# Two more of eight strip pairs by seven block products in an fp32 two-layer decoder trunk on one NeuronCore

## The chip, the cores and the metric

The kernel runs on one core of one Trainium2 chip. A core has a matrix engine (TensorE, PE in the profile), a vector engine (VectorE, DVE), a scalar engine (ScalarE, ACT), GpSimd (POOL), a synchronising engine that issues transfers here (SyncE, SP) and 16 DMA engines. Each engine works through its own queue in order and waits on semaphores for the others. The metric is the device time of one execution in microseconds, the median of the runs; lower is better.

## The reference

Two layers of a decoder on 256 tokens of width 2048, all in fp32. Each layer is a mixer and then an MLP with squared ReLU, each followed by a layer norm of `ALPHA * x + f(x)`. The change touches the MLP alone:

```python
def squared_relu_mlp(x, w1, w2):     # w1: 2048 x 8192, w2: 8192 x 2048
    h = jax.nn.relu(x @ w1)
    return (h * h) @ w2

for layer in range(DEPTH):           # DEPTH = 2
    ...
    x = layer_norm(ALPHA * x + mix, ln_mix_g[layer], ln_mix_b[layer])
    x = layer_norm(ALPHA * x + squared_relu_mlp(x, mlp_w1[layer], mlp_w2[layer]), ...)
```

## The kernel before

**Numbers.** Every fp32 operand of a product is split into two fp32r parts: hi is a copy made by ACT, lo is the difference that DVE makes from it. One block product is then three matmuls (`three_products`: x_hi w_hi, x_hi w_lo, x_lo w_hi), each of a 128x128 stationary tile and 512 columns.

**The MLP.** The 8192 hidden columns are worked off as eight pairs of 512-column blocks (`PAIRED`). For each pair there is an up half (x @ w1, 16 K-strips of 128, that is eight strip pairs, the *units* u = 0..7) and a down half (16 chunks of w2). The first pair is worked plainly. The six later pairs of each MLP run through `pair_step`, 12 passes in the whole kernel; `turn` counts them. For PE a pass is 8 units and then 16 down chunks (`down`, 12 matmuls each).

**Units.** `UNITS` gives the kind of each unit. A unit is a 256x256 piece of x (2 token tiles by 2 K-strips) times a 256x1024 piece of w1 (2 by 2 blocks of 128x512). An O unit takes eight block products, as two `wide_chunk`s of 12 matmuls. An S unit takes seven (a Winograd form of Strassen's product): `plain_products`, three products with weights as loaded and 9 matmuls, and `summed_products`, four products with sums of weights and 12 matmuls. The sums of x it needs are made once per MLP (`sums_of_x`); the sums of weights are made in every pass by DVE (`weight_sums`). The products of all S units gather in PSUM banks of their own and are joined at the end of the up half (`join_products`, `complete`), turned in 32x32 blocks (`blocks_turned`) and moved through a transfer of 16 pieces (`move_hidden`, an *exchange*; two of them per pass), squared (`squared`), split (`hidden_hi`, `hidden_lo`) and used by the down half.

**The weights' way.** SP loads 1 MB per unit or two down chunks into one of four raw places (`raw_unit`), when the place is free, which is told by the count of splits that DVE has finished (`s_lo`). ACT splits off hi into a place of a ring (`NRING` places of 1024 columns), when PE has finished with that place's last user (`RING_PRIOR`, the planner `ring_plan` gives it); DVE makes lo beside it; PE multiplies. An O unit needs two places, an S unit two for the 1536 plain columns and two for the 2048 summed ones, a down chunk one.

**DVE's order in `pair_step`** is written out by hand: the splits of the units, their sums, two additions to the residual (`add_down`, L1517) for the pair before, one square and two splits of the hidden rows, then the down half's splits. PE's first S unit waits until the fourth `add_down` has emptied its PSUM banks. In the profile, L1919 is a split of 1024 columns on DVE, L1926 that of the plain weights (1536), L1933 that of the summed weights (2048), L1947 and L1951 make sums, L2021 joins products; on ACT L790, L796 and L804 are the same three splits and L839 a copy of one product; L1017 to L1019 are the three matmuls.

Of the kernel before, what the change touches and what calls it, by code (L numbers as in the profile page):

```python
# [26 lines left out]
F32 = mybir.dt.float32  # L27
# [7 lines left out]
P = 128  # L35
S = 256
# [51 lines left out]
UNITS = "OSOSOSSO"  # L88
KT_PAIR = (0, 4, 1, 5, 2, 6, 7, 3)
# [5 lines left out]
NRING = 6  # L95
WIDE_BANKS = (2, 0)
S_A21_A22, S_A21_LESS_A11, S_2, S_4 = range(4)
T_1, T_3, T_2, T_4 = range(4)


def ring_plan():
    slot, prior, users, at = {}, {}, {}, 0
    for turn in range(2):
        for k in range(PAIR_CHUNKS):
            width = 2 if k < DOWN and k // 2 in SUMMED else 1
            if k == DOWN + 8:
                at += 2
# [9 lines left out]
JOIN = DOWN + 10  # L117
FIRST_SLOT = {k: k % NSPL if k < JOIN else k - JOIN for k in range(PAIR_CHUNKS)}
FIRST_PRIOR = {k: k - NSPL if k < JOIN else (k - 2, k - 2, k - 6, k - 6, None, None)[k - JOIN] for k in range(PAIR_CHUNKS)}
# [67 lines left out]
def build(nc, x, positions, ev_w_in, ev_conv_w, ev_conv_b, ev_gate_a_w, ev_gate_a_b, ev_gate_x_w,  # L187
# [12 lines left out]
    with ExitStack() as ctx:  # L200
# [14 lines left out]
        with nc.sbuf_tensor("rg", [P, 6, 4, S], F32) as rg:  # L215
            pass
        w_more = [sb(name, [P, NRING - NSPL, CK, CN], F32R) for name in ("w_more_hi", "w_more_lo")]
        more_sums = sb("more_sums", [P, 2, 4, S])
# [5 lines left out]
        late = sb("late", [P, 2048])  # L224
# [9 lines left out]
        sp_k = sb("sp_k", [P, 4, FT_RNN])  # L234

# [77 lines left out]
        s_wsum = sem("weight_sums_made")  # L313
        s_prod, s_copied, s_final = sem("products_joined"), sem("first_product_copied"), sem("pair_completed")
# [37 lines left out]
        def _(sp):  # L352
# [21 lines left out]
            def mlp(layer, b0):  # L374
# [114 lines left out]
        def _(act):  # L489
# [279 lines left out]
            def mlp(n, b0):  # L769
# [22 lines left out]
                def plain_hi(blk, u):  # L792
# [4 lines left out]
                                         ACT.Copy).then_inc(s_hi, 1)  # L797
# [1444 lines left out]
```

## Time and profile before

| | |
|---|---|
| median of 3 runs | 2122.17 us (2120.60 to 2123.29) |
| the profiled execution | 2122.97 us, its span 2121.2 us |
| PE busy | 2098.9 us, 99% |
| PE loading stationary tiles (PEld) | 1751.8 us, 83% |
| DVE busy | 1596.4 us, 75% |
| ACT busy | 1055.1 us, 50% |
| granted TensorE clock | 0.999 |
| transfers | 426.18 MB, mean 201 GB/s |

PE's matmuls are pipelined, so their durations overlap and its busy share says only that it is seldom idle; what a matmul costs is the distance from one start to the next. The same holds for DVE and ACT on a small scale: an instruction starts before the one in front is shown as ended. A time in brackets behind a row is the idle time of the engine before it and who ended it.

### The profile page before, as it was taken

The numbers are of one execution on the slowest core, as the hardware profiler recorded it, in microseconds if no ns is written. First come the engines' busy times: TensorE is split into PE (matmuls) and PEld (weight loads), VectorE is DVE, ScalarE is ACT, GpSimd is POOL, SyncE is SP. The second block draws the span as 40 slices with busy tenths as digits, with TensorE's granted clock in tenths as the row PEclk, the third lists the DMA queues.
The fourth block names the chain that finished last, engine by engine and source line by source line (L and its number), as shares of the span: only waits on it lengthen the run. The fifth ranks groups of instructions, "written<-read, shape, count | busy, mean of one in ns | idle before, by whom it ended". The sixth has DMA issues, their size and how long they took to land.

```text
span 2121.2 us, 26630 instructions
## 1 busy us (share of the span) xinstructions
PE 2098.9 (99%) x9860; PEld 1751.8 (83%) x9860; DVE 1596.4 (75%) x1623; ACT 1055.1 (50%) x1196; POOL 25.6 (1%) x38
## 2 busy tenths in 40 slices
PE   9999999999999999999999999999999999999998
PEld 7888887888888888888888888888888888888886
DVE  6766666859788788696687767577686977978876
ACT  5445656435445354453645544555354554544543
POOL 2000000000000000000000000000000000000001
PEclk9999999999999999999999999999999999999999
DMA  9554564666566566666464555554666655656563
GB/s 286 180 177 159 173 244 161 216 217 220 180 213 220 198 209 209 227 227 238 159 220 158 182 177 177 174 185 161 230 203 228 212 195 198 236 196 214 204 228 149
DMA packets 216122, 426.18 MB, mean 201 GB/s; under 512 B 14993, under 2 KB 50049, under 8 KB 215025
## 3 DMA queue, kind: packets, MB, share of 16 engines
q1 hardware_dynamic: 214208, 415.75, 58.1%
q0 software_dynamic: 1840, 9.44, 1.3%
q8 instruction: 48, 0.79, 0.2%
q14 instruction: 26, 0.21, 0.0%
HBM read 406.26 MB, written 2.10 MB: 193 GB/s over the span
## 4 chain that ended last, share of the span: by engine, by line
PE 87%; DVE 3%; SPq 3%; DMA 3%; issue 2%; ACT 1%; POOL 0%; DVEq 0%; POOLq 0%
PE ps L1017 18%; PE ps L1019 17%; PE ps L1018 17%; PE ps L929 10%; PE ps L955 6%; PE ps L957 5%; PE ps L956 5%; PE ps L933 5%; SPq L379 3%; DMA raw<-in_mlp_w 1%; DMA raw<-in_ev_w_in 1%; PE ps L1130 0%; DVE res L1517 0%; DVE w_lo L1926 0%; DVE late L1951 0%
## 5 line engine op out<-in xcount | busy, mean ns | idle before, releaser
L790 ACT ACTIVATE w_hi<-raw 128x1024 fp32r<-128x1024 f32 x284 | 294.9, 1058 | 317.8 <-PE ps L1019 312.6
L1422 DVE TENSOR_TENSOR w_lo<-raw,w_hi 128x1024 fp32r<-128x1024 f32 x264 | 319.6, 1219 | 127.9 <-ACT w_hi L498 127.1
L1919 DVE TENSOR_TENSOR w_lo<-raw,w_hi 128x1024 fp32r<-128x1024 f32 x284 | 342.5, 1219 | 88.9 <-ACT w_hi L790 88.7
L498 ACT ACTIVATE w_hi<-raw 128x1024 fp32r<-128x1024 f32 x256 | 267.5, 1056 | 170.4 <-PE ps L957 113.8
L1017 PE MATMUL ps<-w_hi,yT 128*128 128x512 f32 x812 | 316.3, 390 | 0.0
L1019 PE MATMUL ps<-w_hi,yT 128*128 128x512 f32 x812 | 316.0, 389 | 0.0
L1018 PE MATMUL ps<-w_lo,yT 128*128 128x512 f32 x812 | 315.9, 389 | 0.0
L929 PE MATMUL ps<-xT,w_hi 128*128 128x512 f32 x1016 | 259.0, 396 | 2.1 <-DVE xT L1467 1.0
L929 PEld LDWEIGHTS ps<-xT,w_hi 128*128 128x128 f32 x1016 | 183.1, 188 | 36.7 <-issue 1.5
L1017 PE MATMUL ps<-w_hi,xT 128*128 128x512 f32 x524 | 204.8, 391 | 2.8 <-DVE res L1517 2.4
L1018 PE MATMUL ps<-w_lo,xT 128*128 128x512 f32 x524 | 203.9, 389 | 0.0
L1019 PE MATMUL ps<-w_hi,xT 128*128 128x512 f32 x524 | 203.9, 389 | 0.0
L790 ACT ACTIVATE w_more_hi<-raw 128x1024 fp32r<-128x1024 f32 x100 | 104.3, 1057 | 153.9 <-PE ps L1019 153.9
L1017 PEld LDWEIGHTS ps<-w_hi,yT 128*128 128x128 f32 x812 | 152.4, 188 | 32.0 <-DVE w_lo L1919 0.3
L1019 PEld LDWEIGHTS ps<-w_hi,yT 128*128 128x128 f32 x812 | 152.4, 188 | 31.8
L1018 PEld LDWEIGHTS ps<-w_lo,yT 128*128 128x128 f32 x812 | 152.4, 188 | 31.3
L1919 DVE TENSOR_TENSOR w_more_lo<-raw,w_more_hi 128x1024 fp32r<-128x1024 f32 x100 | 118.8, 1220 | 70.8 <-ACT w_more_hi L790 70.8
L1017 PE MATMUL ps<-w_more_hi,yT 128*128 128x512 f32 x412 | 161.0, 391 | 0.0
L1018 PE MATMUL ps<-w_more_lo,yT 128*128 128x512 f32 x412 | 160.3, 389 | 0.0
L1019 PE MATMUL ps<-w_more_hi,yT 128*128 128x512 f32 x412 | 160.3, 389 | 0.0
L933 PEld LDWEIGHTS ps<-xT,w_lo 128*128 128x128 f32 x1016 | 136.0, 190 | 9.5 <-issue 0.7
L933 PE MATMUL ps<-xT,w_lo 128*128 128x256 f32 x1016 | 142.6, 284 | 0.9 <-DVE w_lo L1422 0.9
(273 smaller groups left out, 3248.2 us busy)
## 6 DMA issues: line engine op xcount, KB each, us to landing
raw<-in_mlp_w SPq DMA_DIRECT2D x256, 1024.0 KB, 5.2
raw<-in_od_w_in SPq DMA_DIRECT2D x48, 1024.0 KB, 5.1
raw<-in_ev_w_in SPq DMA_DIRECT2D x36, 1024.0 KB, 5.1
raw<-in_ev_w_out SPq DMA_DIRECT2D x16, 1024.0 KB, 5.1
raw<-in_od_w_out SPq DMA_DIRECT2D x16, 1024.0 KB, 5.1
ks<-cross SPq DMA_DIRECT2D x256, 32.0 KB, 1.9
ks<-qs SPq DMA_DIRECT2D x256, 32.0 KB, 1.9
raw<-in_ev_w_in SPq DMA_DIRECT2D x8, 512.0 KB, 8.8
```

The lines of the kernel that those rows point to most:

```text
L498: nc.scalar.activation(flat(w_hi[:, k % NSPL]), flat(raw[:, k % NRAW]), ACT.Copy).then_inc(s_hi, 1)
L790: nc.scalar.activation(slot_part(0, slot, 2), flat(raw[:, k % NRAW]), ACT.Copy).then_inc(s_hi, 1)
L929: return nc.tensor.matmul(ps[:, f], w_hi[:, k % NSPL, i, f * P:f * P + P], both, start=k == 0 and i == 0, stop=k == BLK - 1 and i == CK - 1)
L933: return nc.tensor.matmul(ps[:, f, S:2 * S], w_lo[:, k % NSPL, i, f * P:f * P + P], xT[:, CK * k + i, 0], start=False, stop=False)
L955: nc.tensor.matmul(bank, src[:, kt + i, 0, toks], hi, start=(start and i == 0), stop=False)
L956: nc.tensor.matmul(bank, src[:, kt + i, 0, toks], lo, start=False, stop=False)
L957: ins = nc.tensor.matmul(bank, src[:, kt + i, 1, toks], hi, start=False, stop=(stop and i == CK - 1))
L1017: nc.tensor.matmul(out, act[0], hi, start=start, stop=False)
L1018: nc.tensor.matmul(out, act[0], lo, start=False, stop=False)
L1019: return nc.tensor.matmul(out, act[1], hi, start=False, stop=stop)
L1422: nc.vector.tensor_tensor(flat(w_lo[:, k % NSPL]), flat(raw[:, k % NRAW]), flat(w_hi[:, k % NSPL]).bitcast(F32), ALU.subtract).then_inc(s_ ...
L1919: nc.vector.tensor_tensor(slot_part(1, slot, 2), flat(raw[:, k % NRAW]), slot_part(0, slot, 2).bitcast(F32), ALU.subtract).then_inc(s_lo, 1)
```

## The change

- `UNITS` goes from OSOSOSSO to SSSOSSSO: six units by seven products, two by eight. `KT_PAIR` puts other strip pairs at the units' turns.
- The ring has eight places instead of six. Planned anew, unit 0 goes to places 0 and 1, whose last user is down chunk 9 of the pass before; its summed weights to 4 and 5 (down chunk 13), unit 1 to 2, 3 and 6, 7 (down chunks 11 and 15).
- The sums of weights are written over the loaded weights in raw, after the plain weights have been split, by four instructions of 512 columns (before: one of 1024, broadcasting one block, and two of 512, into buffers of their own). The plain splits count on new semaphores (`s_plain_hi`, `s_plain_lo`); the summed split counts two on `s_lo`.
- The sums of x come in two batches, four units as before and two later, during the first pair. The second batch is copied by ACT into parts of xT that are no longer needed, for which ACT waits, behind the split of chunk 16, until PE has finished the first pair's up half.
- `late` shares its memory with the ring, like `rg`.
- The second exchange stands behind three up loads on SP, not behind one. The square that starts it stands behind down chunk 13 instead of 10, and the two `add_down` of the down half stand two chunks later.
- PE waits for the third `add_down` before unit 0's plain products and for the fourth before its summed ones; the banks of the products are permuted so that the first to be needed are empty first.

On DVE the queue between unit 5's plain split and its summed split is one place where rows stand in another order. L1926 is the plain split, L1947 and L1951 are sums, L1914 splits hidden rows, L1933 is the summed split; here L1926 and L1933 are unit 5's, the sums unit 6's. Before:

```order
L1926 TENSOR_TENSOR w_lo<-raw,w_hi 128x1536
L1947 TENSOR_TENSOR more_sums<-raw 128x1024
L1912 REGISTER_ALU
L1914 TENSOR_TENSOR yT<-qs,yT 128x4x256
L1949 REGISTER_ALU
L1951 TENSOR_TENSOR more_sums<-raw,more_sums 128x512
L1932 REGISTER_ALU
L1933 TENSOR_TENSOR w_more_lo<-late,w_more_hi 128x2048
```

After, from unit 4's summed split to unit 5's (L1969 is the summed split, L1962 the plain split of unit 6, L1980 to L1985 unit 6's sums):

```order
L1969 TENSOR_TENSOR w_lo<-raw,w_hi 128x2048
L1961 REGISTER_ALU
L1962 TENSOR_TENSOR w_more_lo<-raw,w_more_hi 128x1536
L1980 TENSOR_TENSOR raw<-raw 128x512
L1981 TENSOR_TENSOR raw<-raw 128x512
L1982 REGISTER_ALU
L1983 TENSOR_TENSOR raw<-raw 128x512
L1984 REGISTER_ALU
L1985 TENSOR_TENSOR raw<-raw 128x512
L1968 REGISTER_ALU
L1969 TENSOR_TENSOR w_more_lo<-raw,w_more_hi 128x2048
```

Unit 6's plain split and all of its sums now stand ahead of unit 5's summed split; before, one sum and part of another did, with a split of hidden rows.

On SP the second exchange (`ks<-qs`) in a pass. Before:

```order
L356 DMA raw<-in_mlp_w 128x2x1024
L417 ISA
L379 DMA ks<-qs 32x2x128 x16
L355 REGISTER_ALU
L356 ISA
L356 DMA raw<-in_mlp_w 128x2x1024
```

After:

```order
L369 DMA raw<-in_mlp_w 128x2x1024
L368 REGISTER_ALU
L369 ISA
L369 DMA raw<-in_mlp_w 128x2x1024
L368 REGISTER_ALU
L369 ISA
L369 DMA raw<-in_mlp_w 128x2x1024
L430 ISA
L392 DMA ks<-qs 32x2x128 x16
```

Units 1 and 2 are now loaded ahead of the exchange, unit 3 behind it.

The core of the diff. The plan:

```diff
-UNITS = "OSOSOSSO"
-KT_PAIR = (0, 4, 1, 5, 2, 6, 7, 3)
+UNITS = "SSSOSSSO"
+KT_PAIR = (4, 5, 6, 0, 7, 2, 3, 1)
...
-NRING = 6
+NRING = 8
+N_FIRST = 4
+N_LATER = NS - N_FIRST
+KT_SUMMED = 2 * (BLK - NS)
+SKIPS = (DOWN + 2, DOWN + 6)
```

On SP, in `pair_step`:

```diff
-                        up_unit(blk, i + 2, u)
-                        if u == 0:
+                        up_unit(blk, i, u, 2)
+                        if u == 2:
                             sp.wait_ge(s_sq, i * 2 + (h0 + 3))
                             move_hidden(1)
```

On ACT, the summed split, the copies in the first pair and the order of a pass:

```diff
                 def summed_hi(blk, u, turn):
                     e = SUMMED.index(u)
-                    act.wait_ge(s_wsum, turn * (3 * NS) + (3 * e + 3))
+                    act.wait_ge(s_wsum, turn * (4 * NS) + (4 * e + 4))
                     act.wait_ge(s_used, blk * BLK + (RING_PRIOR[2 * u + 1] + 1))
-                    nc.scalar.activation(slot_part(0, RING_SLOT[2 * u + 1], 4), w_sums[e % 2], ACT.Copy).then_inc(s_hi, 1)
+                    nc.scalar.activation(slot_part(0, RING_SLOT[2 * u + 1], 4), raw_unit(2 * u), ACT.Copy).then_inc(s_hi, 2)
...
+                    if k == DOWN:
+                        act.wait_ge(s_sums, 8 * layer + 8)
+                        act.wait_ge(s_used, blk * BLK + DOWN)
+                        src = late_sums.rearrange("p (n s) -> p n s", s=P)
+                        nc.scalar.activation(cells_hl[0], src[:, 0:NS], ACT.Copy).then_inc(s_sum_hi, 1)
+                        nc.scalar.activation(more_cells[:, 0], src[:, NS:4 * N_LATER], ACT.Copy).then_inc(s_sum_hi, 1)
...
+                    plain_hi(blk, 0)
+                    plain_hi(blk, 1)
+                    summed_hi(blk, 0, turn)
+                    summed_hi(blk, 1, turn)
+                    plain_hi(blk, 2)
+                    hidden_hi(i * 2 + 2, 0, blk * BLK)
+                    hidden_hi(i * 2 + 2, 1, blk * BLK)
+                    summed_hi(blk, 2, turn)
+                    hi(6)
+                    hi(7)
+                    plain_hi(blk, 4)
+                    plain_hi(blk, 5)
+                    summed_hi(blk, 4, turn)
+                    plain_hi(blk, 6)
+                    summed_hi(blk, 5, turn)
+                    summed_hi(blk, 6, turn)
```

On PE, in `pair_step`:

```diff
                             if first:
-                                pe.wait_ge(s_sum_lo, layer + 1)
+                                pe.wait_ge(s_sum_lo, 3 * layer + 3)
+                                pe.wait_ge(s_added, i * 4 + (n0 + 3))
+                            plain_products(blk, u, turn, first, last)
+                            if first:
                                 pe.wait_ge(s_added, i * 4 + (n0 + 4))
-                            plain_products(blk, u, first, last)
                             summed_products(blk, u, first, last)
```

On DVE, the sums of weights:

```diff
+                def weight_sums(u, turn):
+                    done = turn * (4 * NS) + 4 * SUMMED.index(u)
                     w_12, w_11, w_22, w_21 = (raw_unit(2 * u)[:, j * CN:j * CN + CN] for j in range(4))
...
+                    dve.wait_ge(s_plain_lo, turn * NS + (SUMMED.index(u) + 1))
+                    nc.vector.tensor_tensor(w_11, w_12, w_11, ALU.subtract).then_inc(s_wsum, 1)
+                    nc.vector.tensor_tensor(w_12, w_12, w_22, ALU.subtract).then_inc(s_wsum, 1)
+                    dve.wait_ge(s_wsum, done + 2)
+                    nc.vector.tensor_tensor(w_22, w_22, w_11, ALU.subtract).then_inc(s_wsum, 1)
+                    dve.wait_ge(s_wsum, done + 3)
+                    nc.vector.tensor_tensor(w_21, w_21, w_22, ALU.subtract).then_inc(s_wsum, 1)
```

On DVE, the up half of `pair_step`:

```diff
+                    plain_lo(blk, 0, turn)
+                    weight_sums(0, turn)
                     add_down(blk, i, 2, -4)
-                    plain_lo(blk, 1)
-                    sums(3, 0)
+                    plain_lo(blk, 1, turn)
+                    weight_sums(1, turn)
+                    summed_lo(blk, 0)
                     squared(b, 1)
                     add_down(blk, i, 3, 0)
                     summed_lo(blk, 1)
...
+                    plain_lo(blk, 2, turn)
+                    weight_sums(2, turn)
                     hidden_lo(b, 0)
...
                     hidden_lo(b, 1)
+                    summed_lo(blk, 2)
+                    lo(6)
+                    lo(7)
+                    plain_lo(blk, 4, turn)
+                    weight_sums(4, turn)
+                    plain_lo(blk, 5, turn)
+                    weight_sums(5, turn)
+                    summed_lo(blk, 4)
+                    plain_lo(blk, 6, turn)
+                    weight_sums(6, turn)
                     summed_lo(blk, 5)
...
                     summed_lo(blk, 6)
                     lo(14)
                     lo(15)
```

## Rows read from the trace of the kernel before

**Rows 1.** The page's head: span, then busy time, share and instructions of each engine.

```profile
span 2121.2 us, 26630 instructions
PE 2098.9 (99%) x9860; PEld 1751.8 (83%) x9860; DVE 1596.4 (75%) x1623; ACT 1055.1 (50%) x1196; POOL 25.6 (1%) x38
```

**Rows 2.** Stretches: us, PE, PEld, DVE, ACT, POOL busy, clock, DMA share, GB/s.

```profile
684.50:769.40 84.90, 84.59 (x374) 69.58 (x373) 68.74 (x61) 40.84 (x35) 0.00 (x0) 1.00 0.62 210
...
733.80:775.20 41.40, 41.09 (x181) 33.59 (x180) 40.29 (x35) 25.88 (x21) 0.00 (x0) 1.00 0.64 210
775.20:818.70 43.50, 43.50 (x193) 36.02 (x193) 28.60 (x27) 14.96 (x14) 0.00 (x0) 1.00 0.61 210
```

**Rows 3.** Waits of the whole run: who for whom, us in total, times, longest.

```profile
DVE late L1947 <- DMA raw<-in_mlp_w: 89.9, 12, 8.8
...
PE ps L1017 <- DVE res L1517: 2.4, 6, 0.7
```

**Rows 4.** PE in order of time, one matmul each; then L839 by its line.

```profile
721.77 0.39 PE L1018 MATMUL ps<-w_lo,yT 128*128 128x512 f32 x1
...
733.79 0.39 PE L1017 MATMUL ps<-w_hi,xT 128*128 128x512 f32 x1
...
739.00 0.39 PE L1019 MATMUL ps<-w_hi,xT 128*128 128x512 f32 x1
739.70 0.49 PE L1017 MATMUL ps<-w_hi,xT 128*128 128x512 f32 x1 [0.31 <-DVE res L1517]
...
762.34 0.39 PE L1017 MATMUL ps<-w_more_hi,yT 128*128 128x512 f32 x1
...
L839 ACT ACTIVATE ks<-ps x12: 598/598/598, 515.4 to 2018.2; 128x512 f32<-128x512 f32 x12
```

**Rows 5.** ACT in order of time: start, duration, instruction, idle time before it.

```profile
431.02 1.06 ACT L790 ACTIVATE w_hi<-raw 128x1024 fp32r<-128x1024 f32 x1 [1.66 <-PE ps L1019]
...
728.74 1.49 ACT L796 ACTIVATE w_hi<-raw 128x1536 fp32r<-128x1536 f32 x1 [4.57 <-DMA raw<-in_mlp_w]
734.04 1.92 ACT L804 ACTIVATE w_more_hi<-late 128x2048 fp32r<-128x2048 f32 x1 [3.82 <-PE ps L1019]
...
770.02 0.60 ACT L839 ACTIVATE ks<-ps 128x512 f32<-128x512 f32 x1 [0.70 <-PE ps L1019]
```

**Rows 6.** DVE in order of time: the first pair, then one pass.

```profile
432.11 1.23 DVE L1919 TENSOR_TENSOR w_lo<-raw,w_hi 128x1024 fp32r<-128x1024 f32 x1 [1.49 <-ACT w_hi L790]
...
728.66 1.23 DVE L1947 TENSOR_TENSOR late<-raw 128x1024 f32<-128x1024 f32 x1 [8.44 <-DMA raw<-in_mlp_w]
...
734.41 1.75 DVE L1926 TENSOR_TENSOR w_lo<-raw,w_hi 128x1536 fp32r<-128x1536 f32 x1
736.08 1.22 DVE L1947 TENSOR_TENSOR more_sums<-raw 128x1024 f32<-128x1024 f32 x1
...
738.35 1.22 DVE L1517 TENSOR_TENSOR res<-ps,res 128x1024 f32<-128x1024 f32 x1
739.49 2.28 DVE L1933 TENSOR_TENSOR w_more_lo<-late,w_more_hi 128x2048 fp32r<-128x2048 f32 x1
741.68 0.68 DVE L1951 TENSOR_TENSOR more_sums<-raw,more_sums 128x512 f32<-128x512 f32 x1
...
759.32 2.28 DVE L1933 TENSOR_TENSOR w_more_lo<-late,w_more_hi 128x2048 fp32r<-128x2048 f32 x1
...
772.39 0.68 DVE L2021 TENSOR_TENSOR ks<-qs,ps 128x512 f32<-128x512 f32 x1
772.99 0.68 DVE L2021 TENSOR_TENSOR qs<-qs,ps 128x512 f32<-128x512 f32 x1
773.71 0.69 DVE L2021 TENSOR_TENSOR qs<-ks,ps 128x512 f32<-128x512 f32 x1
```

**Rows 7.** SP's transfer queue: start, time of the issues, transfer, count.

```profile
712.99 10.22 SPq L379 DMA_DIRECT2D ks<-qs  x16
723.48 55.99 SPq L356 DMA_DIRECT2D raw<-in_mlp_w  x14
```

More of the change, by code:

```diff
@@ L1228, in cells, with wide_chunk @@
                     return [xT[:, kt, h, tok * P:tok * P + P] for h in range(2)]
-                def wide_chunk(blk, k, slot, kt, start, stop):
+                def wide_chunk(blk, k, slot, kt, starts, stop):
                     pe.wait_ge(s_lo, blk * BLK + (k + 1))
@@ L1235, in wide_chunk, with plain_products @@
                             hi, lo = (slot_block(h, slot, half) for h in range(2))
-                            ins = three_products(ps[:, WIDE_BANKS[half] + tok], cells(kt, tok), hi, lo, start, stop)
+                            bank = WIDE_BANKS[half] + tok
+                            ins = three_products(ps[:, bank], cells(kt, tok), hi, lo, bank in starts, stop)
                     ins.then_inc(s_used, 1)
-                def plain_products(blk, u, first, last):
+                def plain_products(blk, u, turn, first, last):
@@ L1243, in plain_products @@
                     slot, kt = RING_SLOT[2 * u], CK * KT_PAIR[u]
-                    s_4 = [v[:, S_4, SUMMED.index(u)] for v in sum_cells]
+                    s_4 = [sum_cell(S_4, SUMMED.index(u), h) for h in range(2)]
                     w_11, w_22, w_21 = ([slot_block(h, slot, j) for h in range(2)] for j in range(3))
-                    pe.wait_ge(s_lo, blk * BLK + (2 * u + 1))
-                    three_products(ps[:, 6], cells(kt, 0), *w_11, first, last)
-                    three_products(ps[:, 0], cells(kt + 1, 0), *w_21, False, False)
@@ L1249, in plain_products @@
-                    three_products(ps[:, 2], s_4, *w_22, False, False).then_inc(s_used, 1)
+                    pe.wait_ge(s_plain_lo, turn * NS + (SUMMED.index(u) + 1))
+                    three_products(ps[:, 4], cells(kt, 0), *w_11, first, last)
+                    three_products(ps[:, 0], cells(kt + 1, 0), *w_21, first, False)
+                    three_products(ps[:, 2], s_4, *w_22, first, False).then_inc(s_used, 1)
                 def summed_products(blk, u, first, last):
                     slot, kt, e = RING_SLOT[2 * u + 1], CK * KT_PAIR[u], SUMMED.index(u)
-                    s_1, s_2, s_3 = ([v[:, j, e] for v in sum_cells] for j in (S_A21_A22, S_2, S_A21_LESS_A11))
@@ L1255, in summed_products @@
-                    t_1, t_2, t_3, t_4 = ([slot_block(h, slot, j) for h in range(2)] for j in (T_1, T_2, T_3, T_4))
+                    s_1, s_2, s_3 = ([sum_cell(j, e, h) for h in range(2)] for j in (S_A21_A22, S_2, S_A21_LESS_A11))
+                    t_3, t_1, t_2, t_4 = ([slot_block(h, slot, j) for h in range(2)] for j in (T_3, T_1, T_2, T_4))
                     pe.wait_ge(s_lo, blk * BLK + (2 * u + 2))
-                    three_products(ps[:, 4], s_2, *t_2, first, last)
-                    three_products(ps[:, 5], s_3, *t_3, first, last)
+                    three_products(ps[:, 5], s_2, *t_2, first, last)
```

176 lines of the change are left out of this document (79 added, 97 removed).

## The prediction

> **What bounds the kernel now.** First the page's head: the profiled execution spans 2121.2 us with TensorE (PE) busy 99% and VectorE (DVE) 75% [rows 1]. An average over stages says little, so the second view is the busy time of one pass of the pair loop, cut in two. The pass is regular: its one ScalarE (ACT) copy at L839 comes 12 times, and (770.02 - 515.4) / 3 gives 84.87 us a pass [rows 4, 5]. DVE works 68.74 us of such a pass [rows 2], but not evenly: in the up half (8 strip pairs, 180 matmuls) it is busy 40.29 of 41.4 us, in the down half 28.60 of 43.5 [rows 2]. So in the up half two engines are full at once. The third view is who waits for whom: PE waits on DVE for little (2.4 us in 6 waits behind L1517), while DVE idles 89.9 us, 12 times, for a load of raw weights [rows 3].
>
> PE's pace: from 721.77 to 739.00 stand 76 matmul starts, 0.2267 us each [rows 4]. A pass has 180 + 192 matmuls, 84.33 us; the 0.54 us that are left are the wait behind the last down addition, where 739.00 is followed by 739.70 [rows 4].
>
> How tight DVE already is: the summed weights of unit 5 begin to be split at 759.32 and are done 2.28 us later, at 761.60; PE starts on them at 762.34 [rows 4, 6]. That is 0.74 us of lead.
>
> **What the change removes on PE.** Two more units of eight by seven products instead of eight: 2 x 3 matmuls less, 366 a pass, 82.97 us. It can take the 0.54 us too: the last addition (A3) now stands behind nine matmuls instead of 24, but DVE reaches it just as the last down chunk ends (below). Alone this is 84.87 - 82.97 = 1.90 us a pass, 22.8 us in 12 passes.
>
> **What it adds on DVE.** Prices from start to start, DVE running without a gap [rows 6]: 1024 columns 1.14 us (738.35 to 739.49), 1536: 1.67 (734.41 to 736.08), 2048: 2.19 (739.49 to 741.68), 512: 0.60 (772.39 to 772.99), and 0.72 where the next instruction waits for the result of the one in front (772.99 to 773.71). Before, a summed unit is one sum of 1024, two of 512 and two splits: 1.14 + 1.20 + 1.67 + 2.19 = 6.20; a plain unit is 2.28. After, the four sums are of 512 and stand together, three of the unit's instructions wait for their predecessor: split 1.67 + 0.12, sums 0.60 + 0.72 + 0.72 + 0.60, split 2.19 = 6.62. A pass goes from 4 x 6.20 + 4 x 2.28 = 33.9 to 6 x 6.62 + 2 x 2.28 = 44.3 us: 10.4 more, nearly all of it in the half where DVE has 1.1 us free.
>
> The Trainium skill, page "VectorE: DVE Perf Modes", section "The DRAIN you can't avoid", says that a semaphore between chained DVE instructions costs nothing extra. Here the row has 0.72 against 0.60. By the page's rule the twelve dependent steps of the chain below would be 1.44 us shorter, and the total about 17 us lower than mine; I take the row.
>
> **What the eight places give back.** DVE can start the next pass early: unit 0 goes to places that down chunk 9 frees, so its first split can run at T - 14.5 (T is PE's first up matmul; chunk 9 ends six down chunks of 2.72 us, 16.3, before T; ACT's 1536 columns take 1.49 [rows 5]). Before, DVE waited for a load there until 728.66, T - 5.1 [rows 6], because the second exchange (10.22 us of issues on SyncE's queue) stood between the loads of units 0 and 1 [rows 7]. That wait goes: three loads now stand ahead of the exchange. Behind it stands only unit 3's load, and on DVE the square behind the exchange. The exchange starts at about T - 20 (after down chunk 13's split) and ends near T - 8; the square's turn on DVE is T - 1. Cost nothing; if the exchange ran 7 us late, A3 and PE would wait.
>
> But the lead is only two units: places 6 and 7, for unit 1's summed weights, are those of the last two down chunks and come free at T. From there DVE's queue can be added up. ACT starts 0.25 after T (734.04 against 733.79) and takes 1.92 [rows 4, 5]; DVE follows 0.03 behind ACT (431.02 + 1.06 to 432.11) [rows 5, 6]:
> summed split of unit 1 from T + 2.20 to 4.39; unit 2's plain split and sums (1.79 + 2.64) to 8.82; two hidden splits to 11.10; unit 2's summed split, 2.28 to its end, 13.38; with 0.13 from DVE's end to PE (738.35 + 1.22 to 739.70) PE has it at 13.51. PE wants it after 51 matmuls, 11.56: a stall of 1.95.
> Two plain chunks to 15.57; unit 4's split and sums to 20.00; unit 5's to 24.43; unit 4's summed split to PE at 26.84, wanted after 96 matmuls, 21.76: 5.1 behind.
> Unit 6's split and sums come next, to 31.05, ahead of unit 5's summed split, which PE has at 33.46 and wants after 117 matmuls, 26.52: 6.94 behind. Unit 6's own (done 35.5) is wanted at 38.2 by then and does not wait; nor does the down half, where ACT and the places set the pace and DVE has the slack that it had.
> So PE stops three times in the up half, 1.9, 3.1 and 1.9 us, in sum 6.94. The restart after a wait cost 0.07 in the pass before (0.54 less the gap's 0.47). A pass: 82.97 + 7.0 = 90.0 us, **5.14 more**, and 12 x 5.14 = 61.7 us.
>
> **Once per MLP.** In the first pair ACT now waits, behind chunk 16's split, for the up half's end, because the late sums of x are written over xT; then it makes two copies of 768 and 256 columns, about 1.1 us by 0.60 for 512 and 1.06 for 1024, and only then splits chunk 17: 0.25 + 1.1 + 1.06 + 1.25 (DVE) + 0.13 = 3.8 against PE's 2.72. About 1.1 us, twice: 2.2. The five extra DVE instructions there lie in gaps (DVE 432.11 waited 1.49) [rows 6]. Nothing or 3 us are the ends.
>
> Sum against the profiled execution, 2122.97: + 61.7 + 2.2 = 2186.9; the median is 0.8 lower, so **2186 us**.
>
> **Rivals.** *The lead is enough:* work 10 to 15 us earlier on DVE covers the added 10.4, PE never waits in the up half: 2122.2 - 22.8 + 2.2 = 2101.6, faster. For it: a pass's DVE sum is 68.7 + 10.4 = 79.1, under 82.97. Its place is unit 5's summed split; it decides from where the queue between T + 2.20 and that split is 7 us shorter. Against it: every piece of that queue has a row, and the gate at T is a place, not a choice. 4%.
> *The clock falls too:* PE now stops for up to 3.1 us three times in 22; if it then ran for as long at half speed (1.2 GHz instead of 2.4), half of 3.1 us would be lost after each stop, and the next stop hides the first two at least in part: 12 x 1.55 to 12 x 3.1 us more, 2204 to 2223. The trace before has granted clock 1.00 in every stretch read [rows 2] and no such stop, so it cannot say. The Trainium skill, page "TensorE: Matmul & The Clock Gate", part on the HAM clock gate, has the array fall to half clock after an idle stretch; no run here shows it yet. 8%.
> *Loads come late:* a place in raw is given back, as before, when the unit's summed weights are split, but that now comes late: unit 6's load goes out at T + 13.4. A load takes about 5 us, so it has landed by 19 and is wanted at 24; if each pass lost 2 us to it, 2210. 3%.
> *The chain without the 0.12 steps:* 5.5 behind instead of 6.94, 2169; in my range.
>
> **How the numbers follow.** My mechanism has 83%. Its low end: no dependent steps and nothing once per MLP, 2167, some 3 less if ACT answers faster; its high end: each wait across engines 0.2 longer (five on the chain), 12 us more, 2198. To leave out no more than 2 in 10 the range goes into the clock's case: 2164 to 2206. A measurement of this kernel can tell 0.2% (4 us) from no change; slower by more holds 94%, faster 4%, between them 2% for a queue that happens to fit PE's gain.
>
> **What would show it.** Right: passes of about 90 us; PE waiting on the summed splits (w_lo, w_more_lo) about 6.9 us a pass, on units 2, 4 and 5; no wait on L1517's successor; DVE's wait for loads near nothing; DVE busy about 79 us a pass. Wrong: passes under 85 (the first rival), granted clock under 1 (the second), ACT or DVE waiting for raw loads (the third).

## The result, and the profile after

| | before | after |
|---|---|---|
| median | 2122.36 us | 2224.24 us (2223.82 to 2224.90) |
| span of the profiled execution | 2121.2 us | 2222.0 us |
| one pass | 84.87 us | 93.15 us |
| granted TensorE clock | 0.999 | 0.982 |

The change makes the kernel slower: the ratio is 1.0479, 95% interval 1.0465 to 1.0492. The forecast was 2186 us, so its sign was right, and its size was 38 us short: the time lies above the range.

The page's head after the change, beside [rows 1]. PE has 72 matmuls fewer and yet 25.5 us more of busy time, though a smaller share of a longer span; DVE works 126 us more.

```profile
span 2222.0 us, 26838 instructions
PE 2124.4 (96%) x9788; PEld 1761.2 (79%) x9788; DVE 1722.2 (78%) x1781; ACT 1074.5 (48%) x1200; POOL 25.5 (1%) x38
```

Everything happens in the pair loop. The copy that marks a pass (L839 before [rows 4], now L871) stands at 711.3 and at 804.4, and 524.9 to 990.6 are five passes of 93.15 us. Twelve times 93.15 - 84.87 is 99.4 us; two waits of 1.1 us in the first pairs are the rest. The busy times of that pass, and of two pieces of it (us, then PE, PEld, DVE, ACT, POOL busy, granted clock, DMA share, GB/s), beside [rows 2]:

```profile
711.30:804.40 93.10, 87.11 (x368) 70.80 (x367) 78.89 (x72) 42.33 (x36) 0.00 (x0) 0.96 0.57 193
764.00:772.00 8.00, 6.56 (x22) 5.30 (x23) 7.90 (x9) 2.08 (x3) 0.00 (x0) 0.79 0.77 262
788.00:794.00 6.00, 4.15 (x12) 3.27 (x13) 5.90 (x6) 2.42 (x2) 0.00 (x0) 0.73 0.49 150
```

DVE's 78.9 us a pass are the 79.1 of the forecast. What was not in its sum: the granted clock falls in two places, to 0.79 and 0.73 in the two pieces shown. TensorE's clock has two levels, 2.4 and 1.2 GHz; the lower one is called half clock below. Who waits for whom, whole run (us, times, longest):

```profile
ACT w_more_hi L810 <- PE ps L1051: 128.9, 24, 9.4
...
DVE w_more_lo L1962 <- ACT w_more_hi L810: 53.6, 12, 5.2
...
PE ps L1049 <- DVE res L1553: 38.7, 12, 3.2
...
PE ps L1049 <- DVE w_lo L1969: 32.6, 13, 2.9
```

The waits on the summed splits (L1969), forecast at 6.9 us a pass on units 2, 4 and 5, are there in part: 32.6 us in this row, nearly all at unit 4, and 6.5 us at unit 5 in five passes, together 3.3 us a pass. The first three lines are a chain that was not forecast: ACT waits for PE before it can round a plain unit into its place, DVE waits for ACT, and PE waits 3.2 us in every pass for the fourth `add_down` (L1553).

PE in that pass in order of time. Its first up matmul, T, starts at 760.00:

```profile
760.00 0.39 PE L1049 MATMUL ps<-w_hi,xT 128*128 128x512 f32 x1
...
761.82 0.39 PE L1051 MATMUL ps<-w_hi,yT 128*128 128x512 f32 x1
765.44 0.49 PE L1049 MATMUL ps<-w_hi,yT 128*128 128x512 f32 x1 [3.23 <-DVE res L1553]
...
767.40 0.63 PE L1050 MATMUL ps<-w_lo,yT 128*128 128x512 f32 x1
767.83 0.63 PE L1051 MATMUL ps<-w_hi,yT 128*128 128x512 f32 x1
...
786.71 0.39 PE L1051 MATMUL ps<-w_more_hi,yT 128*128 128x512 f32 x1
789.85 0.50 PE L1049 MATMUL ps<-w_hi,yT 128*128 128x512 f32 x1 [2.75 <-DVE w_lo L1969]
...
791.00 0.63 PE L1050 MATMUL ps<-w_lo,yT 128*128 128x512 f32 x1
791.43 0.63 PE L1051 MATMUL ps<-w_hi,yT 128*128 128x512 f32 x1
...
796.15 0.40 PE L1051 MATMUL ps<-w_hi,more_cells 128*128 128x512 f32 x1
796.50 0.50 PE L1049 MATMUL ps<-w_more_hi,xT 128*128 128x512 f32 x1
```

After nine matmuls PE stops for 3.4 us, then for 2.9 us at unit 4's summed weights. Behind each stop of this pass some eight matmuls start 0.43 us apart instead of 0.2267.

That is not so in every pass. Of the twelve, one has no half clock behind the first stop, and four have none behind unit 4's, such as this one, whose eighth matmul starts 1.73 us after the first (789.85 to 792.28, 2.43 us, in the pass above):

```profile
976.13 0.50 PE L1049 MATMUL ps<-w_hi,yT 128*128 128x512 f32 x1 [2.87 <-DVE w_lo L1969]
...
977.86 0.39 PE L1050 MATMUL ps<-w_lo,yT 128*128 128x512 f32 x1
```

The passes are equally long all the same: all ten between two marks take 93.1 us. DVE in the pass with T at 760.00:

```profile
748.14 0.69 DVE L1980 TENSOR_TENSOR raw<-raw 128x512 f32<-128x512 f32 x1
748.75 0.68 DVE L1981 TENSOR_TENSOR raw<-raw 128x512 f32<-128x512 f32 x1
749.46 0.69 DVE L1983 TENSOR_TENSOR raw<-raw 128x512 f32<-128x512 f32 x1
750.19 0.69 DVE L1985 TENSOR_TENSOR raw<-raw 128x512 f32<-128x512 f32 x1
...
756.28 1.76 DVE L1962 TENSOR_TENSOR w_more_lo<-raw,w_more_hi 128x1536 fp32r<-128x1536 f32 x1 [4.27 <-ACT w_more_hi L810]
...
764.08 1.22 DVE L1553 TENSOR_TENSOR res<-ps,res 128x1024 f32<-128x1024 f32 x1
765.21 2.28 DVE L1969 TENSOR_TENSOR w_more_lo<-raw,w_more_hi 128x2048 fp32r<-128x2048 f32 x1
...
794.16 2.28 DVE L1969 TENSOR_TENSOR w_more_lo<-raw,w_more_hi 128x2048 fp32r<-128x2048 f32 x1
```

The row of ACT that DVE waits for at 756.28:

```profile
754.76 1.49 ACT L810 ACTIVATE w_more_hi<-raw 128x1536 fp32r<-128x1536 f32 x1 [8.45 <-PE ps L1051]
```

From 765.21 DVE runs without a gap to unit 5's summed split at 794.16: 28.95 us, where the forecast has 28.85 (from T + 2.20 to 31.05). But it starts at T + 5.21 instead of T + 2.20, because unit 1's plain split stands at 756.28, behind a wait of 4.27 us. The four sums are the forecast's too: 0.61, 0.71, 0.73 us from start to start.

So two theories for the missing 3 us a pass. **GATE:** unit 1's plain weights get a place too late; DVE's queue is shifted as a whole, and the half clock is hidden behind the next wait for DVE. **CLOCK:** the half clock after each stop makes the pass longer by itself.

### The profile page after: what moved, and what is told of

Read it like the earlier page. It is cut to its first block, busy times and chain, and to the rows that moved or that the text cites. A ratio compares the mean times of both kernels' runs of the same rounds, so it can differ in the third digit from the quotient of the medians.

```text
span 2222.0 us, 26838 instructions
## 1 busy us (share of the span) xinstructions
PE 2124.4 (96%) x9788; PEld 1761.2 (79%) x9788; DVE 1722.2 (78%) x1781; ACT 1074.5 (48%) x1200; POOL 25.5 (1%) x38
## 4 chain that ended last, share of the span: by engine, by line
PE 76%; DVE 17%; issue 4%; ACT 2%; DMA 1%; POOL 0%; DVEq 0%; POOLq 0%; ACTq 0%
PE ps L1049 14%; PE ps L1051 14%; PE ps L1050 14%; PE ps L961 10%; PE ps L987 5%; PE ps L989 5%; PE ps L988 5%; PE ps L965 5%; DVE w_lo L1969 3%; DVE w_more_lo L1962 2%; DVE w_lo L1962 2%; DVE w_more_lo L1969 2%; DVE raw L1983 2%; DVE raw L1981 2%; DVE w_more_lo L1955 1%
## 5 line engine op out<-in xcount | busy, mean ns | idle before, releaser
L1458 DVE TENSOR_TENSOR w_lo<-raw,w_hi 128x1024 fp32r<-128x1024 f32 x264 | 319.4, 1218 | 126.3 <-ACT w_hi L511 125.6
L1049 PE MATMUL ps<-w_hi,yT 128*128 128x512 f32 x748 | 304.6, 407 | 73.0 <-DVE res L1553 38.7
L511 ACT ACTIVATE w_hi<-raw 128x1024 fp32r<-128x1024 f32 x256 | 267.5, 1056 | 169.5 <-PE ps L989 114.0
L804 ACT ACTIVATE w_hi<-raw 128x1024 fp32r<-128x1024 f32 x208 | 215.0, 1056 | 249.9 <-PE ps L1051 246.5
L1955 DVE TENSOR_TENSOR w_lo<-raw,w_hi 128x1024 fp32r<-128x1024 f32 x208 | 248.3, 1218 | 104.8 <-ACT w_hi L804 104.7
L1051 PE MATMUL ps<-w_hi,yT 128*128 128x512 f32 x748 | 301.5, 403 | 0.0
L1049 PE MATMUL ps<-w_more_hi,yT 128*128 128x512 f32 x476 | 185.2, 389 | 0.0
L1050 PE MATMUL ps<-w_more_lo,yT 128*128 128x512 f32 x476 | 185.2, 389 | 0.0
L1051 PE MATMUL ps<-w_more_hi,yT 128*128 128x512 f32 x476 | 185.2, 389 | 0.0
L1955 DVE TENSOR_TENSOR w_more_lo<-raw,w_more_hi 128x1024 fp32r<-128x1024 f32 x128 | 152.6, 1215 | 27.2 <-ACT w_more_hi L804 27.2
L804 ACT ACTIVATE w_more_hi<-raw 128x1024 fp32r<-128x1024 f32 x128 | 129.4, 1048 | 74.5 <-DMA raw<-in_mlp_w 61.0
L818 ACT ACTIVATE w_hi<-raw 128x2048 fp32r<-128x2048 f32 x48 | 91.9, 1915 | 143.1 <-DVE raw L1985 82.2
L1049 PE MATMUL ps<-w_hi,xT 128*128 128x512 f32 x380 | 150.6, 396 | 0.0
L1050 PE MATMUL ps<-w_lo,xT 128*128 128x512 f32 x380 | 150.2, 395 | 0.0
L1051 PE MATMUL ps<-w_hi,xT 128*128 128x512 f32 x380 | 149.5, 394 | 0.0
```

Source lines behind the costliest of these rows:

```text
L511: nc.scalar.activation(flat(w_hi[:, k % NSPL]), flat(raw[:, k % NRAW]), ACT.Copy).then_inc(s_hi, 1)
L804: nc.scalar.activation(slot_part(0, slot, 2), flat(raw[:, k % NRAW]), ACT.Copy).then_inc(s_hi, 1)
L1049: nc.tensor.matmul(out, act[0], hi, start=start, stop=False)
L1050: nc.tensor.matmul(out, act[0], lo, start=False, stop=False)
L1051: return nc.tensor.matmul(out, act[1], hi, start=False, stop=stop)
L1458: nc.vector.tensor_tensor(flat(w_lo[:, k % NSPL]), flat(raw[:, k % NRAW]), flat(w_hi[:, k % NSPL]).bitcast(F32), ALU.subtract).then_inc(s_ ...
```

## The experiments

**e1_swap: give unit 1's plain weights the place that comes free earlier.** The planner gives places in the order of the chunks. Unit 0's summed weights (k = 1) got 2 and 3, free since down chunk 11; unit 1's plain ones (k = 2) got 4 and 5, free after down chunk 13 at T - 5.4. Here they change places; unit 0's summed weights are needed later.

```diff
-        for k in range(PAIR_CHUNKS):
+        for k in (0, 2, 1, *range(3, PAIR_CHUNKS)):
```

> The changed kernel with one thing altered: in the ring plan unit 1's plain weights get places 2 and 3 (freed by down chunk 11, 10.9 us before PE's up half) and unit 0's summed weights places 4 and 5 (chunk 13, 5.4 us before); in the changed kernel it is the other way round. Theory GATE: the 38 us beyond my forecast come from that place: DVE's queue starts about 3 us later in every pass and is the path up to unit 5's summed weights. It expects no wait of PE behind the last down addition, a pass of 90.0 to 90.3 us instead of 93.15, and 2187 us (2184 to 2193). Theory CLOCK: the 38 us are the two stretches of 8 matmuls per pass at 0.427 instead of 0.227 us (2 x 8 x 0.2 x 12 = 38); at least one of them stands behind stalls that stay, so 2205 or more.

Measured: 2201.28 us (2197.88 to 2204.46), ratio 1.0365 (1.0348 to 1.0383). The gate goes: the fourth `add_down` stands at 755.92, 0.2 us after T (755.72: 50 matmuls before 767.05), and PE no longer waits for it. From there the forecast's queue can be read off. DVE:

```profile
755.92 1.23 DVE L1553 TENSOR_TENSOR res<-ps,res 128x1024 f32<-128x1024 f32 x1
758.02 2.29 DVE L1969 TENSOR_TENSOR w_more_lo<-raw,w_more_hi 128x2048 fp32r<-128x2048 f32 x1 [0.88 <-ACT w_more_hi L818]
...
782.98 1.76 DVE L1962 TENSOR_TENSOR w_more_lo<-raw,w_more_hi 128x1536 fp32r<-128x1536 f32 x1 [0.35 <-ACT w_more_hi L810]
```

PE:

```profile
767.05 0.39 PE L1051 MATMUL ps<-w_hi,yT 128*128 128x512 f32 x1
769.30 0.50 PE L1049 MATMUL ps<-w_hi,yT 128*128 128x512 f32 x1 [1.86 <-DVE w_lo L1969]
...
782.68 0.50 PE L1049 MATMUL ps<-w_hi,yT 128*128 128x512 f32 x1 [1.26 <-DVE w_lo L1969]
...
789.77 0.50 PE L1049 MATMUL ps<-w_more_hi,xT 128*128 128x512 f32 x1 [2.00 <-DVE w_more_lo L1969]
...
791.83 0.63 PE L1050 MATMUL ps<-w_more_lo,xT 128*128 128x512 f32 x1
792.26 0.63 PE L1051 MATMUL ps<-w_more_hi,xT 128*128 128x512 f32 x1
...
1816.40 0.50 PE L1049 MATMUL ps<-w_more_hi,xT 128*128 128x512 f32 x1 [1.56 <-DVE w_more_lo L1969]
```

DVE's queue starts at T + 2.30 (forecast 2.20); PE has unit 2's summed weights at T + 13.58 (13.51), unit 4's at T + 26.96 (26.84), unit 5's at T + 34.05 (33.46). But behind the last of these stops nothing waits any more, and some eight matmuls at half clock lengthen the pass. Seven of the ten passes between marks take 92.2 to 92.3 us, the three others 90.2, where the forecast has 90.0. The three have the same stop of 1.86 us at unit 2, but no half clock behind it. PE then stops longer at unit 4, 2.88 us, any half clock behind that stop is over before unit 5's summed weights are there, and behind unit 5 there is none. In one of them, with T at 1782.79, PE has unit 5's summed weights at T + 33.61 (the last row). Neither theory has it alone: GATE's 2187 is missed by the clock, and CLOCK's 2205 or more isn't reached, since the gate was worth 23 us.

**e2_less_pe: take work from PE.** The third product of unit 3's two chunks is left out in the passes, 8 matmuls of 0.2267 us.

```diff
+                            if short:
+                                act = cells(kt, tok)
+                                nc.tensor.matmul(ps[:, bank], act[0], hi, start=bank in starts, stop=False)
+                                ins = nc.tensor.matmul(ps[:, bank], act[0], lo, start=False, stop=False)
+                                continue
```

> The changed kernel, and in every pass the third product (x's low part) of unit 3's two chunks is left out: 8 matmuls, 1.81 us of PE at full clock, between the first stretch at low clock and PE's wait for unit 4's summed weights. The result lacks that part. Theory GATE: PE has slack there, since DVE's queue sets the end; the pass stays 93.15 us and the time 2224 (2221 to 2227), PE only waits 1.8 us longer for unit 4. Theory CLOCK (PE at its lower clock is the path): 12 x 1.81 = 22 us less, 2202.

Measured: 2227.44 us (2226.45 to 2228.50), ratio 1.0493 (1.0476 to 1.0511). 21.8 us of matmuls less bring nothing: PE waits longer for unit 4's summed weights, 4.7 us at most instead of 2.9. Between the two places PE's own pace isn't the bound. GATE's 2224 is nearly met, CLOCK's 2202 is not; the 3 us more go with a granted clock of 0.974 instead of 0.982.

**e3_warm: keep the clock up through the gate.** 14 matmuls on data that nobody uses stand ahead of the wait for the fourth `add_down`.

```diff
+                                for _ in range(14):
+                                    nc.tensor.matmul(ps[:, 3], xT[:, 0, 0, 0:P], xT[:, 0].rearrange("p h s -> p (h s)"),
+                                                     start=True, stop=True)
                                 pe.wait_ge(s_added, i * 4 + (n0 + 4))
```

> The changed kernel with 14 more matmuls (3.2 us) per pass into bank 3, which the next unit by eight overwrites; they stand between unit 0's plain products and the wait for the last down addition, so PE works where it waited 3.2 us. Theory GATE: the first stretch at low clock goes, the granted clock rises from 0.982 to about 0.99, and the time stays at 2224 (2221 to 2228), since PE waits for DVE afterwards. Theory CLOCK: one of two slow stretches gone, 12 x 8 x 0.2 = 19 us less, 2205.

Measured: 2224.68 us (2222.82 to 2225.34), ratio 1.0477 (1.0459 to 1.0494). The half-clock matmuls behind the gate are gone and the clock is 0.991, but the time is the same; PE now stops at unit 2 instead, 1.23 us at 776.88. In the changed kernel the first fall of the clock is hidden, because PE waits for DVE again afterwards.

**e4_less_sums: take work from DVE.** The last two of four sums are left out in units 4 and 5, 2.9 us a pass on the queue that the forecast calls the path.

```diff
+                    few = u in (4, 5)
+                    nc.vector.tensor_tensor(w_12, w_12, w_22, ALU.subtract).then_inc(s_wsum, 3 if few else 1)
+                    if few:
+                        return
```

> The changed kernel, and the last two sums of weights of units 4 and 5 (of four each) are left out, so the result lacks them: 2 x 1.44 us less on DVE in the queue ahead of unit 5's summed weights. Theory GATE: the queue is the path, 2.88 us a pass less, 12 x 2.88 = 34.6 us, 2189 (2186 to 2196). Theory CLOCK: PE's loss at the low clock stays, at most the stall for unit 4 gets shorter: 2215 or more.

Measured: 2251.55 us (2244.47 to 2253.44), ratio 1.0599 (1.0578 to 1.0619). Less work on the bound engine, and 27 us **more**: this is where GATE, taken alone, falls, while CLOCK's 2215 or more holds. PE at unit 5:

```profile
801.62 0.80 PE L1049 MATMUL ps<-w_more_hi,xT 128*128 128x512 f32 x1 [3.56 <-DVE w_more_lo L1969]
802.21 0.63 PE L1050 MATMUL ps<-w_more_lo,xT 128*128 128x512 f32 x1
802.64 0.63 PE L1051 MATMUL ps<-w_more_hi,xT 128*128 128x512 f32 x1
```

DVE ahead of it:

```profile
794.82 1.76 DVE L1962 TENSOR_TENSOR w_more_lo<-raw,w_more_hi 128x1536 fp32r<-128x1536 f32 x1 [2.19 <-ACT w_more_hi L810]
```

The stop at unit 4 is gone, but DVE then waits 2.19 us itself, for the place of unit 6's plain weights, which PE still uses for unit 4's. The stop for the fourth `add_down` stays, and the next one, of 3.56 us, now stands at unit 5, with some dozen half-clock matmuls behind it and no later wait to hide them.

**e7_swap_busy: e1_swap without the fall of the clock.** Ahead of the summed products of units 2, 4 and 5 PE multiplies by zeros (8, 6 and 9 matmuls) into a bank that it adds to anyway.

```diff
+                def keep_busy(count, bank, start):
+                    for _ in range(count):
+                        nc.tensor.matmul(ps[:, bank], zeros[:], xT[:, 0].rearrange("p h s -> p (h s)"),
+                                         start=start, stop=start)
...
+                    keep_busy({2: 8, 4: 6, 5: 9}.get(u, 0), 7, False)
                     pe.wait_ge(s_lo, blk * BLK + (2 * u + 2))
```

> The swapped places again, and PE is kept busy while it waits for DVE: 8, 6 and 9 matmuls with a stationary tile of zeros, which add nothing to the sums, ahead of the waits for the summed weights of units 2, 4 and 5 (1.8, 1.4 and 2.0 us, each shorter than the wait there). Of the twelve passes with swapped places five took 90.2 to 90.3 us and the others about 92.3, with 8 matmuls at 0.427 us behind the last wait. Theory QUEUE AND CLOCK: the queue of DVE gives 90.2, the rest is the lower clock after the last wait, where no later wait hides it. It expects the granted clock near 1.0, every pass at 90.1 to 90.4, and 2186 (2183 to 2190). Theory QUEUE ALONE: the passes of 92.3 have another cause (a place or a load that comes late), and the time stays at 2201.

Measured: 2192.81 us (2192.01 to 2193.92), ratio 1.0334 (1.0317 to 1.0351), granted clock 0.998, and every pass between marks takes 90.5 us. 23 matmuls **more** in each pass make e1_swap 8.5 us faster, so QUEUE ALONE falls; the time is 3 us above what QUEUE AND CLOCK allowed, and 7 us above the forecast's 2186. Part of that is the edit's own price. DVE ends unit 5's summed weights at 785.16, and with the forecast's 0.13 us from DVE's end to PE they could be used at 785.29; the nine matmuls on zeros hold PE until 785.60, 0.3 us too long. First a row of DVE, then two of PE:

```profile
782.88 2.28 DVE L1979 TENSOR_TENSOR w_more_lo<-raw,w_more_hi 128x2048 fp32r<-128x2048 f32 x1
783.51 2.25 PE L1289 MATMUL ps<-xT,zeros 128*128 128x512 f32 x9
785.60 0.40 PE L1052 MATMUL ps<-w_more_hi,xT 128*128 128x512 f32 x1
```

**e8_less_sums_busy: e4_less_sums without the fall of the clock.** The same, with 14 matmuls by zeros at the gate and 14 at unit 5.

```diff
+                    keep_busy({5: 14}.get(u, 0), 7, False)
                     pe.wait_ge(s_lo, blk * BLK + (2 * u + 2))
...
+                                keep_busy(14, 3, True)
```

> The kernel without the last two sums of weights of units 4 and 5 (its result lacks them), and PE kept busy in its two long waits: 14 matmuls on zeros ahead of the wait for the last down addition and 14 ahead of unit 5's summed weights (3.2 us each). Without them this kernel took 95.6 us a pass, 13 matmuls at 0.427 us behind each of the two waits, and DVE waited for ACT and ACT for the place of unit 4's plain weights. Theory QUEUE AND CLOCK: shorter work on DVE gathers the waiting in fewer and longer waits, after which the clock stays low longer, and the first slow stretch delays PE and through the place DVE; with the clock kept up the queue alone is left, 93.15 - 2.88 = 90.3 us a pass, 2190 (2185 to 2196). Theory QUEUE ALONE: the clock is not the cause, 2245 or more.

Measured: 2209.57 us (2208.72 to 2210.15), ratio 1.0411 (1.0393 to 1.0428), clock 0.998, passes of 92.0 us against 95.6 in e4_less_sums. So 3.6 us of each pass there were the clock, and QUEUE ALONE falls here too. 92.0 is not the 90.3 that was expected, and the difference is one row, DVE's wait for unit 6's place:

```profile
784.55 1.76 DVE L1973 TENSOR_TENSOR w_more_lo<-raw,w_more_hi 128x1536 fp32r<-128x1536 f32 x1 [1.67 <-ACT w_more_hi L813]
```

**e5_swap_exch: undo the later exchange.** In e1_swap the second exchange goes back behind one up load.

```diff
-                        if u == 2:
+                        if u == 0:
                             sp.wait_ge(s_sq, i * 2 + (h0 + 3))
                             move_hidden(1)
```

> The swapped places, and the second exchange again behind one up load instead of three. Theory QUEUE AND CLOCK: unit 1's load then goes out behind the exchange, 10 us before PE's up half, lands 5 us later, and DVE starts on unit 1 at about 3 us before the up half instead of 8; the wait behind the last down addition is back with some 3 to 4 us a pass, and the time is 2225 (2215 to 2240). Theory HIDDEN: the exchange's place in the queue costs nothing since the places are free too late anyway, 2201.

Measured: 2253.85 us (2252.23 to 2255.30), ratio 1.0617 (1.0599 to 1.0635), 53 us more than e1_swap, twice what was expected; the granted clock is 0.973 against 0.984. SP's queue (start, time of the issues, transfer, count):

```profile
752.51 10.21 SPq L392 DMA_DIRECT2D ks<-qs  x16
762.99 29.49 SPq L369 DMA_DIRECT2D raw<-in_mlp_w  x7
```

ACT:

```profile
768.02 1.49 ACT L810 ACTIVATE w_hi<-raw 128x1536 fp32r<-128x1536 f32 x1 [10.02 <-DMA raw<-in_mlp_w]
```

Unit 1's load stands behind 10.2 us of issues, ACT waits 10.02 us for it, and PE's wait for the fourth `add_down` returns (61.2 us in 12 times, the longest 10.5). That part of the change is needed: with the early place it is worth 53 us. Some 21 us of them fall in the first pass of each MLP, where the wait is 10.5 and 10.0 us; the ten passes between marks are 3.1 us longer each (94.7 against 91.7), the clock's part included.

**e6_five: what DVE can carry.** Five units by seven, spread out, with a ring laid out by hand so that each unit gets places that are long free, and the splits of hidden rows late. This is another kernel with the change's parts: eight places, sums over the loaded weights, the late exchange.

```diff
-UNITS = "SSSOSSSO"
-KT_PAIR = (4, 5, 6, 0, 7, 2, 3, 1)
+UNITS = "SSOSOSSO"
+KT_PAIR = (4, 5, 0, 6, 1, 7, 3, 2)
...
+RING = {0: (0, 1), 1: (4, 5), 2: (2, 3), 3: (6, 7), 4: (0,), 5: (1,), 6: (4, 5), 7: (2, 3), 8: (0,), 9: (1,),
+        10: (6, 7), 11: (4, 5), 12: (2, 3), 13: (0, 1), 14: (6,), 15: (7,), 16: (4,), 17: (5,), 18: (2,), 19: (3,),
+        20: (0,), 21: (1,), 22: (6,), 23: (7,), **{24 + n: (n,) for n in range(8)}}
```

> Five units by seven products instead of six, in the order S S O S O S S O; the sums over the loaded weights, eight places and the exchange behind three loads stay. The places are given by a table in the order in which DVE needs them, the two hidden splits stand late in DVE's queue, unit 5's plain split ahead of unit 3's summed one, and the late copy of sums of x in the first pair behind chunk 19, where ACT waits for PE anyway. Theory QUEUE AND CLOCK: each S unit costs DVE 6.6 us for 4.8 of PE, an O unit 2.3 for 5.4; with three O units DVE's queue from the gate at the start of the up half is done before every need, by 0.4 us at the tightest (unit 6's summed weights); 369 matmuls, 83.65 us a pass, 12 x 1.2 us less than before: 2108 (2104 to 2116), granted clock near 1.0. Rival PLACES: with eight places any third to last S unit comes late, waits of 1 us or more a pass remain and the gain is gone, 2120 or more.

Measured: 2117.62 us (2116.93 to 2118.59, 10 runs), ratio 0.9978 (0.9968 to 0.9987): below the kernel before by 4.7 us, but not 14; it lies between the two theories' ranges. PE waits for no unit. The one wait left in a pass is another `add_down`, the first of the down half. PE:

```profile
709.09 0.39 PE L1047 MATMUL ps<-w_more_hi,yT 128*128 128x512 f32 x1
709.93 0.49 PE L1045 MATMUL ps<-w_hi,yT 128*128 128x512 f32 x1 [0.45 <-DVE res L1549]
```

DVE:

```profile
705.17 3.50 DVE L1951 TENSOR_TENSOR w_lo<-raw,w_hi 128x1024 fp32r<-128x1024 f32 x3 [1.50 <-ACT w_hi L801]
708.58 1.22 DVE L1549 TENSOR_TENSOR res<-ps,res 128x1024 f32<-128x1024 f32 x1
```

DVE is idle for 1.50 us, splits chunks 9 to 11, which PE wants later, and only then adds what PE waits for.

**e9_five_add: that addition before the three splits.**

```diff
-                        if k in (DOWN + 11, DOWN + 15):
-                            nb = (k - DOWN - 11) // 4
+                        if k in (DOWN + 8, DOWN + 15):
+                            nb = (k - DOWN) // 15
```

> The kernel of e6_five with one change: VectorE's first down addition (banks 4 and 5, into res) is moved ahead of the splits of down chunks 9, 10 and 11. In e6_five's trace TensorE waits there 0.45 us a pass (12 times) with a restart behind it, 0.84 us between two matmuls instead of 0.227, while VectorE was idle 1.5 us just ahead of those three splits; its passes are 84.45 us instead of 83.65 by the count of matmuls (369 x 0.2267). ADDITION (the whole rest is this one wait): passes of 83.7 us, 12 x 0.75 = 9 us less than e6_five's 2117.6, so 2108 to 2110 us, granted clock near 1. ELSEWHERE (the splits or the other addition become late instead): passes stay at 84.4, 2116 or more.

Measured: 2109.19 us (2108.28 to 2110.61), ratio 0.9939 (0.9925 to 0.9952). Passes are 83.7 us, as ADDITION expected, PE has no wait in the loop, and in one of them DVE has 9 us to spare (columns as above):

```profile
681.80:765.50 83.70, 83.70 (x370) 69.10 (x369) 74.66 (x69) 40.95 (x35) 0.00 (x0) 1.00 0.62 213
```

This version beats both kernels of the case, the one before by 0.6%. The number of units, their order, the places and DVE's order changed together in e6_five, so what each is worth alone isn't shown.

## Why the prediction was right or wrong

**Right: DVE's queue is the path, and its price.** 79.1 us a pass were forecast and 78.9 measured; the chain of four sums takes 0.61, 0.71 and 0.73 us a step; the queue from unit 1's summed split to unit 5's takes 28.95 us for 28.85. The Trainium skill, page "VectorE: DVE Perf Modes", section "The DRAIN you can't avoid", has chained copies take as long with a semaphore behind each as without. Applied to the sums, that would make the dependent steps cost no more than the others; the rows after the change repeat the 0.72 of [rows 6], so taking the row was right. In e1_swap, units 2 and 4 are served within 0.12 us of the forecast, and unit 5 within 0.15 in a pass of 90.2 us.

**Right: the waits in the first pair.** Two copies that make PE wait once per MLP were put at 1.1 us; the trace has 1.18 and 0.34 us from start to start instead of 0.2267 each, 1.07 us more:

```profile
438.46 0.39 PE L1051 MATMUL ps<-w_hi,yT 128*128 128x512 f32 x1
439.64 0.50 PE L1049 MATMUL ps<-w_hi,yT 128*128 128x512 f32 x1 [0.79 <-DVE w_lo L1955]
439.98 0.39 PE L1050 MATMUL ps<-w_lo,yT 128*128 128x512 f32 x1
```

**Right: the exchange costs nothing where it now stands**, and e5_swap_exch shows what it would cost elsewhere. DVE's wait for a load [rows 3] is gone, as forecast. ACT waits 73.5 us in all for loads of MLP weights, 30.9 before; of these waits, those for down chunks and for unit 0 ahead of a pass delay nothing in the changed kernel, since DVE waits 4.27 us for a place after them.

**Wrong: the step on the places ("What the eight places give back").** It took units 0 and 1 up to the fourth `add_down` as free by T - 1, with one gate, unit 1's summed weights at T. That rested on a plan read wrongly, and the section on the change has the same error: unit 0's summed weights do not have places 4 and 5, nor unit 1's plain ones 2 and 3; it is the other way round. The row at 756.28 shows it: unit 1's plain split writes `w_more_lo`, which holds places 4 to 7. So unit 1's plain weights wait for down chunk 13, ACT rounds them at T - 5.24, and DVE still has a split, four sums, unit 0's summed split, the square and the addition ahead of it: 1.80 + 2.66 + 2.20 + 1.14 + 1.13 = 8.9 us from 756.28 to 765.21. The queue starts at T + 5.21, not T + 2.20, and each later hand-over is 3.0 us late: unit 4's at T + 29.85 for 26.84, unit 5's at T + 36.50 for 33.46. Twelve times 3.0 is 36 of the 38 us. e1_swap undoes just this and has the forecast's positions. Its passes of 90.23 us are 2.90 shorter than the changed kernel's 93.13, and twelve times that is 34.8 us; measured with the clock kept up (e7_swap_busy), it is 31.4 us faster, part of the rest being that edit's own price.

**Wrong: the clock as a rival beside the mechanism.** It was given 8% as another way in which things go. It belongs to the mechanism, since a stop of PE for DVE can bring it (1.86 us did so in seven passes of e1_swap), and whether it costs depends on what comes next. In the changed kernel e3_warm shows its first fall to be free. The second is just covered, too: PE reaches unit 5's summed products some 0.1 us before DVE has them (one start at 796.15, so the next would be at 796.38; it is at 796.50); the passes that have no half clock there are no shorter. Where the gate is undone it costs 14 us in the profiled run of e1_swap (seven passes of 92.25 us instead of 90.23), and by the medians e7_swap_busy gets back 8.5 of it; in e4_less_sums it costs 42 us (against e8_less_sums_busy). So in the changed kernel the miss is the gate's. But with the places as the forecast had them (e1_swap) the kernel takes 2201 us and not 2186, and most of that difference is the clock, which the sum had at nothing.

**Mis-sized: the small waits.** Where neither gate nor half clock lengthens it, a pass of e1_swap takes 90.23 us instead of 90.0. Twelve times 0.23 is 2.8 us, nearly all of what the gate leaves of the 38. 0.15 us of it is unit 5's summed weights, at T + 33.61 for 33.46. DVE's wait of 0.35 us for unit 6's place, which the sum never looked at, adds to this only in the seven slow passes of e1_swap; the other passes and e7_swap_busy have none, so it comes with the half clock behind unit 2.

**Left open.** The number of half-clock matmuls behind a stop isn't settled, and the length of the stop alone doesn't give it: the gate of 3.2 us in the changed kernel had none, some six to eight or a dozen behind it in different passes, e1_swap's stop of 1.86 us some eight or none, its stop of 1.26 us none. So how many passes of a kernel are slow couldn't have been forecast from these traces.

## What to carry to other kernels

Before adding up an engine's queue, look up for each step the place that it writes into and whose work frees it, from the plan's own table; here one swap in the order of allocation was worth 23 us, and 31 with the clock kept up. Where TensorE is made to wait, price the half clock behind the stop with it, and ask whether a later wait hides it: an edit that takes work away but leaves a stop where nothing hides what follows it can cost more than it saves (e4_less_sums). When a queue is overfull by a fixed amount, do fewer of the dear units and lay out places for those (e6_five, e9_five_add).

## What the runs showed of the hardware

Stops of 1.86 and 2.00 us (e1_swap) were followed by matmuls 0.427 us apart instead of 0.2267, that is at 1.2 GHz instead of 2.4, in seven passes of twelve; after some eight of them the upper level was back. In other passes a stop of 1.86 us (e1_swap), of 2.87 or even of 3.23 us (the changed kernel) was followed by none. The Trainium skill, page "TensorE: Matmul & The Clock Gate", section "Part 1: The HAM clock gate (the "warmup" mystery)", has start-to-start times of 426.7 ns at the lower level and 215.7 ns at the upper one for 512 columns; the trace agrees with the first, and has 226.7 ns for the second. Matmuls by a stationary tile of zeros held the upper level: with them in the stops, the granted clock is 0.998 (e7_swap_busy, e8_less_sums_busy) against 0.984 and 0.964 without.
